# A state-space recurrence carried over every fourth step, its tables made by VectorE between the halves of the down projection and later turns

## What was changed

- The recurrence is taken over 64 steps of four positions. A drive is the sum over four positions of u with `BT[n][t]`, the input matrix times the t-th power of ab; y of a position inside the four is the carried state times `CT[n][t]`, the output matrix times a power of ab, plus local products of u with a small matrix `K` (distance 0 to 3).
- Four blocks j go together in one VectorE or GpSimd instruction; the scan runs over four blocks at once with `M`, the magnitude with a zero at each block's first step. The identity sums on TensorE become VectorE additions.
- The tables: `Er`, `Ei` get 64 columns for 256; eight input matrices for two, each turned by TensorE in the up projection (blocks 11, 14, ... 32); eight output matrices, by VectorE, between the x additions of the down projection's two halves; `K` by TensorE around the mixer's norm, in place of its 24 filler transposes. Parameters come laid out by the host, in contiguous DMAs.

Cut diff (the address plan, unchanged table arithmetic and longer runs of removed lines, which stand above, are left out):

```diff
@@ -3585,22 +3572,53 @@
         e.activation(self.cs, self.th, ACT.Abs, bias=0.0, scale=1.0).then_inc(*S.up("abs"))
         e.wait_ge(*V.at("cs0"))
         e.activation(self.cs, self.cs, ACT.Sin, bias=0.0, scale=1.0).then_inc(*S.up("cs"))
...
+        e.wait_ge(*self.l3.at("l"))
+        for a in (self.c0[1], self.cr16[1]):
+            e.activation(a, a, ACT.Copy, bias=0.0, scale=-1.0).then_inc(*S.up("nci"))
+        for key in self.order:
+            yield
+            self.turns[key].act(e)
+
+    def product(self, e, x, y, a, b, op, out, mark):
+
+        V, (u0, u1) = self.st.V, self.t16
+        wide = lambda a: a.unsqueeze(2).to_broadcast([128, 32, 16])
+        e.wait_ge(*V.now())
+        e.tensor_tensor(u0, x, wide(a), MUL).then_inc(*V.up())
+        e.tensor_tensor(u1, y, wide(b), MUL).then_inc(*V.up())
+        yield
+        e.wait_ge(*V.now())
+        for g in range(2):
+            rows = slice(64 * g, 64 * g + 64)
+            e.tensor_tensor(out[rows, :, 16 * g:16 * g + 16], u0[rows], u1[rows], op).then_inc(*V.up(mark))
+        yield
+
+    def dve_outputs(self, e):
+
+        e.wait_ge(*self.st.S.at("nci"))
+        for t in range(1, 5):
+            for n, (x, y, op) in enumerate(((self.cr16[0], self.cr16[1], ADD), (self.cr16[1], self.cr16[0], SUB))):
+                for _ in self.product(e, x, y, self.ar[t], self.ai[t], op, self.CT[n][t], "C"):
+                    pass
+
+    def times(self, e, x, y, out):
+
+        V, t1, t2 = self.st.V, self.t1, self.t2
+        (xr, xi), (yr, yi) = x, y
+        for dst, a, b, op in ((out[0], yr, yi, SUB), (out[1], yi, yr, ADD)):
+            e.wait_ge(*V.now())
+            e.tensor_tensor(t1, xr, a, MUL).then_inc(*V.up())
+            e.tensor_tensor(t2, xi, b, MUL).then_inc(*V.up())
+            e.wait_ge(*V.now())
+            e.tensor_tensor(dst, t1, t2, op).then_inc(*V.up())
 
...
+        self.times(e, (ar[2], ai[2]), (ar[2], ai[2]), (ar[4], ai[4]))
+        V.mark("powers")
...
+        yield
+        for t in (3, 2, 1):
+            e.wait_ge(*V.now())
+            self.times(e, (cr, ci), (ar[t], ai[t]), (br[t], bi[t]))
+            yield
         e.wait_ge(*self.l2.at("l"))
-        for n, (a, c, op) in enumerate(((self.bre, self.bim, SUB), (self.bim, self.bre, ADD))):
+        e.wait_ge(*G.at("zeros"))
+        for m, (t, n) in enumerate(self.order):
+            x, y, op = ((self.b16[0], self.b16[1], SUB), (self.b16[1], self.b16[0], ADD))[n]
+            if m >= 2:
+                e.wait_ge(*P.at((f"BT{t + 1}{n}", "t", 1)))
+            yield from self.product(e, x, y, br[t], bi[t], op, self.bb[n].rearrange("p (j c) -> p j c", j=32), ("bb", t, n))
+            if m:
+                self.turns[self.order[m - 1]].dve(e)
+            yield
+        self.turns[self.order[-1]].dve(e)
+        for _ in range(2):
             e.wait_ge(*V.now())
-            e.tensor_tensor(t16[0], a, crb, MUL).then_inc(*V.up())
-            e.tensor_tensor(t16[1], c, cib, MUL).then_inc(*V.up())
+            e.tensor_tensor(t1, cs, cs, MUL).then_inc(*V.up())
...
-        for q in range(1, 8):
+        for q in range(1, 6):
...
+            wr = Er[:, :, w:w + 1].to_broadcast([128, 32, w - 1])
+            wi = Ei[:, :, w:w + 1].to_broadcast([128, 32, w - 1])
+            m = [a[:, 0:32 * (w - 1)].rearrange("p (j t) -> p j t", j=32) for a in tm]
+            for dst, x, y_, op in ((Er, Er, Ei, SUB), (Ei, Ei, Er, ADD)):
+                e.wait_ge(*V.now())
+                e.tensor_tensor(m[0], x[:, :, 1:w], wr, MUL).then_inc(*V.up())
+                yield
+                e.tensor_tensor(m[1], y_[:, :, 1:w], wi, MUL).then_inc(*V.up())
+                yield
+                e.wait_ge(*V.now())
+                e.tensor_tensor(dst[:, :, w + 1:2 * w], m[0], m[1], op).then_inc(*V.up())
...
@@ -3743,7 +3762,7 @@
 
     def pieces(self, c):
 
-        return 0 if self.l or c < 3 else 2 if c < 22 else 1
+        return 0 if self.l or c < 3 else 2 if c < 8 else 1
 
         if self.l == 0:
-            at = {5: 1, 8: 11, 9: 1, 10: 1, 11: 1}
+            at = {11 + 3 * m: 1 for m in range(8)}
 
         def between(e, c):
             for _ in range(at.get(c, 0)):
                 next(steps, None)
 
         self.up.pe(e, between)
+        for _ in steps:
+            pass
 
         def turned(e, n0, k0):
             if (n0, k0) == (512, 0):
...
         if self.l == 0:
-            at = {3: 1, 7: 1, 8: 1, 9: 1, 10: 1}
+            at = {3: 1, **{12 + 3 * m: 1 for m in range(8)}}
         for c in range(44):
             if c < 22:
                 e.wait_ge(*V.at(("c", c)))
                 e.activation(self.aT[:, c, :], self.accs[c % 3], ACT.Silu, bias=0.0, scale=1.0).then_inc(*S.up(("a", c)))
             for _ in range(at.get(c, 0)):
                 next(steps, None)
+        for _ in steps:
+            pass
         for t in range(2):
             e.wait_ge(*self.P.at(("xt", t)))
             e.activation(self.hT[:, 0:4, t * 128:(t + 1) * 128], k.banks[t].rearrange("p (k n) -> p k n", k=4), ACT.Copy, bias=0.0,
@@ -3822,6 +3845,8 @@
                 x = k.X[:, t + 2, n0:n0 + 512]
                 e.wait_ge(*self.down.mark(t, n0))
                 e.tensor_tensor(x, x, self.down.bank(t, n0), ADD).then_inc(*V.up(("x", t, n0)))
+            if self.l == 0 and n0 == 0:
+                k.tables.dve_outputs(e)
 
 
 class Ple(Stage):
...
-    def drive(self, e, p):
+    def steps(self, rs, q):
+
+        return self.hT[rs, q, :].rearrange("p (k i) -> p k i", i=4)
+
+    def drive(self, e, q):
 
         T, k = self.k.tables, self.k
...
+        at = q % 4 * 128
         for n in range(2):
...
+            for i in range(4):
+                for j in range(4):
+                    rs = slice(32 * j, 32 * j + 32)
+                    m = e.matmul(k.banks[q // 4 * 4 + j][:, at + 64 * n:at + 64 * n + 64], T.BT[n][3 - i][rs, q, :], self.steps(rs, q)[:, :, i],
+                                 start=i == 0, stop=i == 3, tile_position=(rs.start, 0))
+        m.then_inc(*self.P.up(("drive", q)))
 
     def pe(self, e):
-        k, T, P, V, S, G = self.k, self.k.tables, self.P, self.V, self.S, self.G
+        V = self.V
         self.enter(e)
-        self.norm.pe(e)
+        self.pe_products(e, 0)
+        self.norm.pe(e, busy=False)
+        self.pe_products(e, 1)
         for mark in self.norm.marks():
             e.wait_ge(*mark)
...
+        for q in range(8):
+            if q == 4:
+                e.wait_ge(*self.S.at(("K", 1)))
+            self.drive(e, q)
+        e.wait_ge(*V.at(("drive", 3)))
+        for q in range(4):
+            self.pe_local(e, q)
+        for q in range(8):
+            if q == 7:
+                e.wait_ge(*V.at(("drive", 7)))
+                self.pe_glu(e, *self.BLOCKS[0])
+            self.pe_y(e, q)
+            if 2 <= q < 6:
+                self.pe_local(e, q + 2)
         for block in self.BLOCKS[1:]:
             self.pe_glu(e, *block)
 
...
+    def pe_products(self, e, b):
+
+        T = self.k.tables
+        for q in range(4 * b, 4 * b + 4):
+            for t in range(4):
+                for n in range(2):
+                    for j in range(4):
+                        o = self.k.banks[6 + b][32 * j:32 * j + 32, q % 4 * 128 + 32 * t:q % 4 * 128 + 32 * t + 32]
+                        rows = T.CT[n][t] if t else T.c0[n]
+                        m = e.matmul(o, T.bb[n][:, 128 * q + 32 * j:128 * q + 32 * j + 32], rows[:, 4 * q + j, :], start=n == 0,
+                                     stop=n == 1, tile_position=(0, 32 * j))
+        m.then_inc(*self.P.up(("K", b)))
+
+    def pe_local(self, e, q):
+
+        T, yb = self.k.tables, self.k.banks[q % 4]
+        if q >= 4:
+            e.wait_ge(*self.V.at(("y", q - 4)))
+        for d in range(4):
+            for j in range(4):
+                rs = slice(32 * j, 32 * j + 32)
+                if d:
+                    o, x = yb[rs, 0:256].rearrange("p (k i) -> p k i", i=4)[:, :, d:4], self.steps(rs, q)[:, :, 0:4 - d]
+                else:
+                    o, x = yb[rs, 0:256], self.hT[rs, q, :]
+                e.matmul(o, T.K[rs, q, d, :], x, start=d == 0, stop=False, tile_position=(rs.start, rs.start))
 
     def pe_y(self, e, q):
 
...
+        T, yb = self.k.tables, self.k.banks[q % 4]
+        e.wait_ge(*self.S.at(("neg", q)))
+        xr, xi = self.xr[q % 3], self.xi[q % 3]
+        for i in range(4):
+            for n, x, end in ((0, xr[:, 0], False), (0, xi[:, 1], False), (1, xr[:, 1], False), (1, xi[:, 0], i == 3)):
+                for j in range(4):
+                    rs = slice(32 * j, 32 * j + 32)
+                    o = yb[rs, 0:256].rearrange("p (k i) -> p k i", i=4)[:, 1:64, i]
+                    m = e.matmul(o, T.CT[n][i + 1][:, 4 * q + j, :], x[:, j, 0:63], start=False, stop=end, tile_position=(0, rs.start))
+        m.then_inc(*self.P.up(("y", q)))
 
     def act(self, e):
         V, S = self.V, self.S
         self.k.root_table(e)
         self.enter(e)
```

(158 more changed lines are left out.)

117 lines of the change are left out of this document (28 added, 89 removed).

## The program it belongs to

```python
def s5_mixer(u, a_re, a_im, log_dt, b_re, b_im, c_re, c_im, d):
    uf = u.astype(f32).reshape(bsz, seq, 64, 16)
    dt = jnp.exp(log_dt)[:, None]
    mag = jnp.exp(lr * dt)                                  # lr, li = a_re, a_im
    ab_re, ab_im = mag * jnp.cos(li * dt), mag * jnp.sin(li * dt)
    ...                                                     # cr, ci = (ab - 1) / a
    bb_re = cr[..., None] * br - ci[..., None] * bi
    bb_im = cr[..., None] * bi + ci[..., None] * br
    bu_re = jnp.einsum('gpc,bsgc->bsgp', bb_re, uf)
    bu_im = jnp.einsum('gpc,bsgc->bsgp', bb_im, uf)
    ...                                                     # x[s] = ab * x[s - 1] + bu[s], complex
    y = (jnp.einsum('gcp,bsgp->bsgc', c_re, xr) - jnp.einsum('gcp,bsgp->bsgc', c_im, xi) + d * uf)
    return y

# layer 1:  y = s5_mixer(h, ...);  g_a, g_b = split(gelu(y) @ od_w_glu);  x = x + g_a * sigmoid(g_b)
# each layer then:  x = x + conv_ffn(rms_norm(x));  x = x + sigmoid(rms_norm(x) @ w_gate) * (p @ w_proj)
```

## Where the time went without the edit

| what | before |
|---|---|
| median time, three runs | 4006.11 us (4003.94 to 4008.31) |
| the profiled execution: its time, its span | 4005.37 us, 4003.5 us |
| TensorE matmul busy over the span | 3495.7 us (87%) |
| VectorE, ScalarE, GpSimd busy over the span | 2449.2, 1101.9, 1257.9 us |
| 3258 to 3453.4 us, norm and up projection of the first feed-forward stage | 195.4 us: PE 188.01, DVE 141.36 us busy |
| 3453.4 to 3530 us, its down projection, two halves | 76.6 us: PE 76.6, DVE 22.0 us busy |
| 3665 to 3729 us, the mixer's gated projection | 64.0 us: PE 61.81, DVE 12.81 us busy |

### Its profile

The page is one execution under the profiler, slowest core; times in us unless marked ns, Lnnn a source line. Parts: engine busy times, 40 slices in busy tenths (PEclk is TensorE's granted clock), DMA queues, the critical chain, the costliest instruction groups (busy, mean ns, idle before and its releaser), DMA issues.

```text
span 4003.5 us, 57035 instructions
## 1 busy us (share of the span) xinstructions
PE 3495.7 (87%) x21449; PEld 1908.8 (48%) x21449; DVE 2449.2 (61%) x5755; ACT 1101.9 (28%) x2907; POOL 1257.9 (31%) x1296
## 2 busy tenths in 40 slices
PE   6977999789999977777988887988777899999999
PEld 3466544664544432323333344444222368656784
DVE  3566435563666777777678865676776448635441
ACT  2354113541232222223223453222232221010100
POOL 1254002540244344444444431444444200015000
PEclk9998999899999999999999998999999999999999
DMA  7311244111699999999999986999999633421343
GB/s 291 125 45 35 102 170 173 56 24 64 269 403 414 421 421 421 413 418 415 408 418 401 421 352 244 411 421 418 421 415 415 236 119 138 152 100 43 141 157 126
DMA packets 160399, 1064.87 MB, mean 266 GB/s; under 512 B 22120, under 2 KB 22424, under 8 KB 34688
## 3 DMA queue, kind: packets, MB, share of 16 engines
q0 software_dynamic: 115504, 817.82, 49.9%
q1 hardware_dynamic: 44624, 243.41, 16.9%
HBM read 1059.69 MB, written 1.46 MB: 265 GB/s over the span
## 4 chain that ended last, share of the span: by engine, by line
PE 58%; DMA 23%; DVE 10%; ACT 4%; issue 3%; POOL 1%; DVEq 0%; ACTq 0%; POOLq 0%
DMA arena<-in_peer_uv,arena 22%; PE psum L2079 13%; PE psum L333 7%; PE psum L293 5%; PE psum L856 5%; PE psum L2038 4%; DVE arena L2256 3%; PE psum L908 3%; PE psum L225 2%; PE psum L3169 1%; PE psum L1253 1%; PE psum L3969 1%; PE psum L3859 1%; PE psum L527 1%; PE psum L1397 1%
## 5 line engine op out<-in xcount | busy, mean ns | idle before, releaser
L2079 PE MATMUL psum<-arena 128*128 128x512 f32 x3072 | 1456.2, 617 | 325.3 <-ACT arena L2126 323.2
L2188 POOL DMA_INDIRECT arena<-in_peer_uv,arena x768 | 866.3, 1128 | 1162.9 <-PE psum L2079 1011.1
L2256 DVE SCALAR_TENSOR_TENSOR arena<-arena 128x1024 bf16<-128x1024 f32 x768 | 940.3, 1225 | 455.5 <-DMA arena<-in_peer_uv,arena 432.9
L2079 PEld LDWEIGHTS psum<-arena 128*128 128x128 f32 x3072 | 572.7, 195 | 1112.9 <-issue 559.1
L2119 ACT ACTIVATE arena<-arena 128x2 f32<-128x2 f32 x384 | 78.1, 203 | 1086.1 <-DVE arena L2256 1085.6
L2126 ACT ACTIVATE arena<-consts,arena 128x128 f32<-128x128 f32 x768 | 271.2, 394 | 238.3 <-DVE arena L2268 237.4
L333 PE MATMUL psum<-arena,ring 128*128 128x256 f32 x1408 | 305.3, 380 | 2.8 <-ACT arena L381 2.8
L333 PEld LDWEIGHTS psum<-arena,ring 128*128 128x128 f32 x1408 | 267.5, 190 | 38.8 <-ACT arena L381 3.3
L856 PE MATMUL psum<-arena,ring 128*128 128x512 f32 x512 | 232.2, 601 | 1.6 <-issue 1.6
L293 PE MATMUL psum<-ring,arena 128*128 128x512 f32 x480 | 207.0, 593 | 0.0
L2038 PE MATMUL psum<-arena,ring 128*128 128x128 f32 (+3 forms) x704 | 182.0, 408 | 4.1 <-ACT arena L1783 4.1
(11 more groups left out here) (544 smaller groups left out, 4337.2 us busy)
## 6 DMA issues: line engine op xcount, KB each, us to landing
arena<-in_ada_w SPq DMA_DIRECT2D x48, 1024.0 KB, 6.4
ring<-in_ffn_w_up SPq DMA_DIRECT2D x44, 1024.0 KB, 4.8
ring<-in_peer_w_query SPq DMA_DIRECT2D x22, 1024.0 KB, 7.3
ring<-in_ffn_w_down SPq DMA_DIRECT2D x20, 1024.0 KB, 4.7
ring<-in_dn_w_qkv SPq DMA_DIRECT2D x16, 1024.0 KB, 8.5
arena<-in_peer_uv,arena POOLq DMA_INDIRECT x768, 12.5
ring<-in_ev_w_in SPq DMA_DIRECT2D x10, 1024.0 KB, 4.9
arena<-gc_d SPq DMA_DIRECT2D x32, 256.0 KB, 3.1
```

The lines of the kernel that those rows point to most:

```text
L2079: m = e.matmul(k.banks[4 + t % 2 * 2 + nh], self.diag[g % self.ND], self.vsl[g % self.NS][:, nh * 512:(nh + 1) * 512], start=u % 8 == 0 an ...
L2188: e.indirect_dma_start(self.uv[g % self.NS], None, self.table(), bass.IndirectOffsetOnAxis(ap=self.eid[u % 6][:, s:s + 1], axis=0)).then_i ...
L2256: e.scalar_tensor_tensor(self.junk[g % 2], self.us[g % self.NS], 1.0, self.h[:, u // 8, :], MUL, MUL, accum_out=self.a[u % 2][:, s:s + 1]) ...
```

## Timing with the edit

Faster: a run takes 0.61% less time than it did.

The changed kernel takes 3979.62 us (median of six runs, 3974.57 to 3981.53) against 4003.72 us for the kernel before in the same comparison (six runs): a ratio of 0.9939, 95% interval 0.9929 to 0.9949, 24.1 us less.

The account below looks back on a forecast made before the run. TensorE was to bound the loop: 17 + 15.5 + 16, about 2 of kernel products and some 6 of waits make 56 us for 88; 32 gained, about 3 more from overlap, 1 lost in feed-forward: 3972 us, range 3954 to 3990.

Parts of the forecast that it names:

- Direction, place and limit: In the mixer's recurrence loop, TensorE, not VectorE, would be the limit: 56 us for the 88; chance of faster 0.92.
- the outputs: In the recurrence loop, 1024 instructions of 63 columns at 15.4 ns each would take 16 us.
- the price of the drives: In the recurrence loop, 512 instructions of 64 columns, at a quarter of 17.0/128 us each, would take 17 us.
- The alternative that I gave: In the recurrence loop, if loads of 128 weight columns set the drives' pace, they would take up to 42 us.
- the second term: At the mixer's entry, about 2 us of kernel products would not fit under the normalisation.
- some 6 us of waits: In the recurrence loop, TensorE would wait some 6 us at the loop's start and for its last state.
- the case for a slower kernel: Short matmuls cost 57 ns, loads 81 ns: outputs 58 us, drives 42, loop some 35 us longer, kernel 4040 us; slower 0.04.
- The local products: In the recurrence loop, 256 instructions like the old output ones would take 15.5 us.
- 1 us lost: In the feed-forward stage, 32 added transposes cost 3.5 us on TensorE, but old turns' waits should go: 1 us lost.
- The output tables: Between the halves of the down projection, VectorE would have time to make the output tables.
- VectorE's passes: In the recurrence loop, eight passes over four blocks each, about 4 us a pass, some 32 us.

## Review

### Why the prediction was right, and which terms of it were off

The forecast was 34 us faster, at 3972 us; the kernel became 24 us faster. Direction, place and limit were right; two terms of the sum were too small, and one was right by luck. In what follows the drives are the 512 short matmuls that sum u over four positions, the kernel products those that make `K`, the local products those that apply it to u, the outputs those that turn the carried state into y, and the entry is the time from the last matmul of the stage ahead to the run of drives.

- Why it became faster: in the loop before, TensorE (86.27 us busy of 88) and VectorE (76.77) were in step, so both had to shrink. Carrying the state over every fourth step cut VectorE's work from the drives to the last output to about 37 us and took TensorE's identity sums away; the mixer went from 158.6 to 135.2 us. With the sums alone taken from the kernel before, it took 3992.46 us, 11 us less, with VectorE busy for 74.4 of 74.4 us of the loop: less than half of the gain. The forecast said that both engines held the loop and that TensorE would be the limit after; both hold.
- The step that failed is the price of the drives. I scaled the old 256-column instructions to 64 columns and got 17 us for 512; they took 26.7 us (+9.7), 52 ns each, because TensorE ran them at a granted clock of 0.50. In one profile with three quarters of the kernel products left out the same 512 drives ran at 1.0 and took 15.2 us, and with dense matmuls among them the stretch was 28.6 us at 1.0 and 47.6 us at 0.5 in two executions of one kernel. So 17 us was a price for the full clock, and the clock should have been a term of its own. The alternative that I gave, 42 us set by the weight loads, is refuted by the 15.2 us.
- Not all of the 11.5 us between 26.7 and 15.2 would reach the end: where the drives were that fast, TensorE then waited 5.0 us for VectorE. About 6.5 us is my estimate of what the half clock cost here, from that one profile.
- The entry was the second term. I counted 2 us of kernel products that don't hide behind the norm; the entry took 18.1 us instead of 10.0 (+6.1 over the forecast). The 512 short products take 5.2 us themselves, and gaps of 2.9, 1.6 and 2.0 us without a releaser stand there, which fit code loading; the norm's transposes queue behind them. With a quarter of the products the entry was 9.6 us. With all of them moved between the drives the entry was 10 us, but there they took 11.8 us, and the kernel took 3984.91 us.
- Right by luck: I counted some 6 us of waits, for VectorE at the loop's start and for the last state. Between the drives and the last y TensorE stood idle for 6.2 us, but in gaps without a releaser, which I had not counted; it waited for no other engine there. The wait at the start did come, with 5.0 us, in the profile whose drives took 15.2 us, so the slow drives hid it.
- Terms that held or were too large: the outputs were 16.7 us busy (16 forecast), 16.3 ns each, and so not near the 57 ns of the case for a slower kernel. The local products took 12.5 us of the chain instead of 15.5; three in four of them have fewer than 256 columns. The chain's parts, 26.7 + 12.5 + 16.3 + 6.2 for the loop and 8.1 more at the entry, are 69.8 us against the 93.3 of before, and give the mixer's 23.5.
- In the feed-forward stage I forecast 1 us lost and 2.3 were gained: two waits for VectorE's input matrices, 2.8 and 2.2 us long, went, and the added turns cost less than that (TensorE's busy time there rose by 2.6 us). The output tables between the halves of the down projection cost nothing: 76.4 us before and after.
- VectorE's passes took 4.8 us instead of the 4 forecast, because GpSimd's products hold its subtraction (1362 ns against 418 with GpSimd only writing). It did not matter to the time: with the collision gone the kernel took 3978.50 us against 3979.62, because TensorE then set the pace. Both had their drives at half the clock; for the full one this is not tested.
- Open: what makes TensorE's clock fall or stay ahead of the drives. In the changed kernel's profile it was granted in full from 3574 to 3580 us, under the kernel products and their gaps, fell to 0.50 as the drives began, and was back at 1.00 only from 3612 us, 4.5 us into the local products. The gaps at the entry were suspected, but without the products at the entry the drives ran at 0.50 as well, in the one profile taken.

### What to carry to other kernels

When a stage is cut into many short matmuls, price them at both levels of TensorE's clock, and give the gaps between them, which fit the loading of their code, a term: scaling old instructions by their columns gave a price for the full clock (17 us, and 15.2 measured), and the changed kernel's drives took 26.7 us at half of it. Where two engines are in step, cut both: taking the work off TensorE alone brought 11 of 24 us. A collision that made one engine's instruction three times as long was worth nothing here, as long as another engine set the end. And compare the terms of a sum one by one with the trace: 6 us of waits were forecast and 6.2 us of idle time found, of another kind.

### What the runs showed of the hardware

- A TensorE that the profile shows busy without a gap can stay at 1.2 GHz. In the stretch of the drives it was busy for 26.70 of 26.70 us at a granted clock of 0.50, and with fillers among the drives, in the slower of two profiles, for 46.70 of 47.60 us. The Trainium skill, "TensorE: Matmul & The Clock Gate", Part 1, says that the engine runs at 1.2 or 2.4 GHz by its recent activity, and that sustained activity releases it. The two levels agree with the trace (0.50 and 1.00); the second half is not borne out for these matmuls, which went on for 26.7 us without a gap and were not released.
- One program can take either level: the kernel with fillers among the drives took about 3975 or 3996 us, the one profile of each group shows the drives at 1.0 and at 0.5, and the mean granted clock of a run (0.969 to 0.972, or 0.963 to 0.966) parted the ten runs in the same way.
- Short f32 matmuls of 32 rows and 128 weight columns, in four row groups in turn, came every 30 ns at full clock (256 in 7.77 us, with three quarters of the kernel products left out).
- VectorE's subtraction of two SBUF tiles took 1362 ns beside GpSimd products that read SBUF, and 418 ns beside memsets. The Trainium skill, "SBUF — State Buffer", section "SBUF: two separate sides", says that a VectorE instruction with two SBUF inputs and a GpSimd instruction that reads SBUF share a port pair, held for a whole instruction. The trace agrees: in one pass GpSimd's product ran from 3603.09 to 3604.61 us, and the subtraction, begun at 3603.39, ended at 3604.89.
